# Seven block products in every down unit of an FFN, the down units placed between up units

## The chip, the core and the metric

The kernel runs on one core of a Trainium2 chip: TensorE (PE) multiplies, VectorE (DVE), ScalarE (ACT) and GpSimd (POOL) work element by element, SyncE (SP) queues the transfers. Each engine takes its own instructions in order, and waits on counters (semaphores) that other engines raise. The metric is device time in microseconds of one launch, the median of several runs. The profile is that of one further execution on the chip.

## What is computed

One decoder layer: an RMSNorm, three mixers (a gated MLP, sliding-window attention and an mLSTM), an output projection, and an FFN with a short convolution. There are 512 prompt positions and 8 sample positions, so 520 columns; the model is 2048 wide, the FFN 5632. The change touches the FFN alone:

```python
def conv_ffn(h, w_up, conv_w, conv_b, w_down, buf):
    z = h @ w_up
    T = z.shape[1]
    zp = jnp.concatenate([buf.astype(z.dtype), z], axis=1)
    zc = conv_b + sum(zp[:, j:j + T] * conv_w[j] for j in range(CONV_W))
    g, a = jnp.split(zc, 2, axis=-1)
    y = (jax.nn.silu(g) * a) @ w_down
    return y, zp[:, -(CONV_W - 1):]
```

## The kernel before

Everything is float32. A product is made from a high and a low part of each operand (float32r): weights high times activations high, high times low, low times high. So each block of weights costs three sets of matmuls of 128x128 weights by 260 columns (half of the 520).

A **unit** is 1 MB of weights, loaded into one of two raw slots by one transfer of SP, and used in **pieces** of 128x512. For a piece ACT writes the high part into a ring slot (`whi`, four slots; it waits on `w_used`, which TensorE raises when it is through with the piece four back), POOL subtracts and writes the low part (`wlo`, raising `w_lo`), and TensorE multiplies.

The 5632 FFN columns are cut into 44 tiles, 11 groups of four. A group has eight **up units** u0 to u7 (a gate tile and a value tile for each of four j; 4 pieces of 24 matmuls, 96 in all) and, one group later, four **down units** m = 0 to 3, each for four of the 16 output tiles. Group 0 has no down units of an earlier group; groups 1 to 9 are a hardware loop; the last group is written out, and behind it the down units of its own tiles are done in another way (`down_mm`, line 857, four units e0 to e3).

Up units with an even number fill PSUM banks 0 and 1 (BANK_B), odd ones banks 2 and 3 (BANK_D). VectorE reads the pair (`read`, line 1853: times the norm's root, into `zg` or `za`), copies ten columns of it to `ztail` (line 1856), and this copy raises `z_free`. The next unit but one waits on `z_free` before it writes to the pair. Then come the convolution (`conv`, lines 1866 and 1868), which ACT starts, the gate (line 1879), its high part by ACT and its low part by VectorE.

A down unit multiplies a 512x512 block of `w_down` by 512x520 gated values. In the plain form (m = 0 and 2) that is four pieces of 24 matmuls in banks 4 to 7. In the seven-product form (m = 1 and 3, `SEVEN`) weights and values are seen as 2x2 blocks, and seven products of sums of blocks give what eight would: 7 pieces of 12 matmuls, 84 in all, that write to bank pairs B, D, A, C, B, A, C in turn. VectorE makes the sums of weight blocks (`weight_sum`, line 1817) and adds each product to the outputs that need it (`take_product`; `qacc` holds a part until the end). The low part of the sixth product's weights is made by VectorE (`weight_low`, line 1822), all other low parts by POOL (`up_split` line 2032, `down_split` line 2044).

The order in a group of the loop, before: u0, u1, then m = 0, 1, 2, 3, then u2 to u7. In the last group: u0 to u7, then m = 0 to 3, then e0 to e3. TensorE's order is written out in its block, and the other engines' blocks follow it by hand: ACT by a table of due places (`due`), VectorE by the order of calls in `ffn_group_dve`, SP by `load_after`, which waits until the low parts of the unit two back are made. Functions that the change touches:

Of the kernel before, what the change touches and what calls it, by code (L numbers as in the profile page):

```python
# [27 lines left out]
P = 128  # L28
# [33 lines left out]
SEVEN = (False, True, False, True)  # L62
NS = sum(SEVEN)
PIECES_OF = [PIECES if x else 4 for x in SEVEN]
LOWS_OF = [PIECES - 1 if x else 4 for x in SEVEN]
Q_AT = [sum(PIECES_OF[:m]) for m in range(GC + 1)]
L_AT = [sum(LOWS_OF[:m]) for m in range(GC + 1)]
S_AT = [sum(SEVEN[:m]) for m in range(GC + 1)]
Q_DOWN, L_DOWN = Q_AT[GC], L_AT[GC]
Q_GRP = 4 * U_GRP + Q_DOWN  # L70
L_GRP = 4 * U_GRP + L_DOWN
# [24 lines left out]
def hybrid_layer(nc, io):  # L96
# [143 lines left out]
    P_LOW = 5  # L240
    E_SLOT = [0, 5, 4, 6]

    def down_bank(m, p):

        return PRODUCTS[p][0] if SEVEN[m] else (BANK_A, BANK_C)[p % 2]

    def last_use(m, p):

        for q in range(Q_AT[m] + p - 1, -1, -1):
            m2 = max(x for x in range(GC) if Q_AT[x] <= q)  # L250
            if down_bank(m2, q - Q_AT[m2]) == down_bank(m, p):
                return q
        return None

    def low_index(p):

        return p if p < P_LOW else p - 1

# [104 lines left out]
    sums = fA.take("sums", [P, 3, 4 * P])  # L363
    qacc = fA.take("qacc", [P, 8, NH])
    g_hi = fA.take("g_hi", [P, 2, 8, NH], F32R)
    g_lo = fA.take("g_lo", [P, 2, 8, NH], F32R)
# [127 lines left out]
    def _(pe):  # L494
# [367 lines left out]
        def down_unit(m, q0, l0, low0, ev0, read0, read1):  # L862

            for p in range(PIECES_OF[m]):
                k, bank, last_q = p % 4, down_bank(m, p), last_use(m, p)
                pe.wait_ge(w_hi, q0 + (Q_AT[m] + p + 1))
                if last_q is not None:
                    pe.wait_ge(s("d_ev"), ev0 + (last_q + 1))
                elif bank == BANK_B:
                    pe.wait_ge(z_free, read0)  # L870
                elif bank == BANK_D:
                    pe.wait_ge(z_free, read1)
                for kind, (w, x) in enumerate(((whi, g_hi), (whi, g_lo), (wlo, g_hi))):
                    if kind == 2 and SEVEN[m] and p == P_LOW:
                        pe.wait_ge(s("w_lo_v"), low0 + (S_AT[m] + 1))
                    elif kind == 2:
                        pe.wait_ge(w_lo, l0 + (L_AT[m] + (low_index(p) if SEVEN[m] else p) + 1))
                    for i in range(2):
                        for j in range(2):
                            if SEVEN[m]:  # L880
                                mm = nc.tensor.matmul(ps[:, bank + j, 0:NH], w[:, k, 2 * i + j, :],  # L881
                                                      x[:, i, PRODUCTS[p][1], :],
                                                      start=(kind == 0 and i == 0), stop=(kind == 2 and i == 1))
                                continue
                            for h in range(2):
                                mm = nc.tensor.matmul(ps[:, bank + h, 0:NH], w[:, k, 2 * j + i, :], x[:, i, 2 * j + h, :],  # L886
                                                      start=(kind == 0 and i == 0 and j == 0),
                                                      stop=(kind == 2 and i == 1 and j == 1))
                mm.then_inc(w_used, 1)
# [33 lines left out]
        for j in range(1, GC):  # L923
            up_units(4 * U_FFN + 8 * j, U_FFN, j)
        with pe.Fori(1, NG - 1) as i:
            q0, l0, use0 = i * Q_GRP + Q_FFN, i * L_GRP + L_FFN, i * 8 + U_FFN
            up_units(l0, use0, 0, None, (i, i * Q_DOWN - Q_DOWN))
            pe.wait_ge(s("par_ready"), i + 1)
            pe.wait_ge(s("g_lo"), i * 6)
            begun(pe)  # L930
            for m in range(GC):
                down_unit(m, q0 + 8, l0 + 8, i * NS + (GC - NS), i * Q_DOWN + (2 - Q_DOWN), use0 + 3, use0 + 4)
            begun(pe)
            with pe.Fori(1, GC) as jj:
                pe.wait_ge(s("d_ev"), i * Q_DOWN)
                up_units(l0 + jj * 8 + L_DOWN, use0 + jj * 2, 0)


        def turn_tail():

            pe.wait_ge(z_free, U_FFN + 8 * NG + 2)
            pe.wait_ge(s("d_ev"), Q_DOWN * (NG - 2) + Q_AT[2] + 2 - 2)
            for r in range(2 * FC // TT):
                tails = ztail[:, TT * r:TT * r + TT, :].rearrange("p t s -> p (t s)")
                t = nc.tensor.transpose(ps[0:TROWS, r // 4, (r % 4) * P:(r % 4 + 1) * P], tails, ident[:])
            t.then_inc(s("t_turn"), 1)

        def turn_y(dt):
# [7 lines left out]
            if dt % 4 == 3:  # L956
                q = dt // 4
                if q >= 2:
                    pe.wait_ge(s("y8_read"), q - 1)
# [5 lines left out]
        q0, l0, use0, ev0 = Q_LAST, L_LAST, last * 8 + U_FFN, Q_DOWN * (last - 1) + 2  # L965
        up_units(l0, use0, 0, None, (last, Q_DOWN * (last - 1)))
        for j in range(1, GC):
            up_units(l0 + 8 * j, use0, j)
        pe.wait_ge(s("par_ready"), last + 1)
        pe.wait_ge(s("g_lo"), last * 6)  # L970
        for m in range(GC):
            if m == GC - 1:
                pe.wait_ge(s("t_read"), 2)
            down_unit(m, q0 + 4 * U_GRP, l0 + 4 * U_GRP, NS * (last - 1) + GC, ev0, use0 + 9, use0 + 10)
            if m == 1:
                turn_tail()
        pe.wait_ge(s("g_lo"), last * 6 + GC)
        pe.wait_ge(s("d_ev"), ev0 + Q_DOWN - 1)
        for m in range(GC):
            for k in down_mm(l0 + 4 * U_GRP + L_DOWN + 4 * m, 4 * m):  # L980
                if m == 0 and k == 0:
                    pe.wait_ge(s("d_ev"), ev0 + Q_DOWN)
# [6 lines left out]
    def _(act):  # L989
# [334 lines left out]
        def gated_hi(n, j):  # L1324
            act.wait_ge(s("f_m"), n + 1)
            nc.scalar.activation(g_hi[:, j % 2, 2 * (j // 2):2 * (j // 2) + 2, :], halves(gms[j][:]), ACT.Copy)                .then_inc(s("g_hi"), 1)

        def mixed_hi(n, i):
            act.wait_ge(s("g_mix"), n + 1)
            nc.scalar.activation(g_hi[:, i, 4:8, :], tmix[:], ACT.Copy).then_inc(s("g_hi"), 1)  # L1330
# [5 lines left out]
        def ffn_group_act(q0, pair0, grp, with_down, ends=False):  # L1336
# [4 lines left out]
            downs = (2, 2 + GC) if with_down else ((U_GRP, U_GRP + GC) if ends else (99, 99))  # L1341
            units = GC * 3 if with_down else U_GRP
            if ends:
                units = U_GRP + 2 * GC
            due = {} if with_down or ends else {(1, 3): [(norm_root, 0, 0)]}
            if with_down or ends:
                due.setdefault((1, 1), []).append((mixed_hi, grp * 2 - 1, 1))
            for j in range(GC):
                g = 2 * j + (GC if with_down and j else 0)
                n = n0 + j  # L1350
                if with_down and j == 0:
                    at = (2, 1), (3, 0), (3, 1), (6, 3)
                elif g + 3 <= units:
                    at = (g + 2, 1), (g + 3, 0), (g + 3, 1), (g + 3, 2)
                else:
                    at = (g + 2, 1), (units, 3), (units, 3), (units, 3)
                due.setdefault(at[0], []).append((start_g, n, j))
                due.setdefault(at[1], []).append((start_a, n, j))
                due.setdefault(at[2], []).append((silu, n, j))
                if ends:  # L1360
                    e_at = ((U_GRP + 3, 4 + j) if j < 3 else (U_GRP + GC, 0))
                    due.setdefault(e_at, []).append((last_hi, n, j))
                else:
                    due.setdefault(at[3], []).append((gated_hi, n, j))
                    if j == 2:
                        due.setdefault((g + 3, 3), []).append((mixed_hi, grp * 2, 0))
            at_piece = 4
            back = 0
            for u in range(1, units + (0 if ends else 1)):
                m = u - downs[0] if downs[0] <= u < downs[1] else None  # L1370
                seven = m is not None and SEVEN[m]
                landed = pair0 + 16 * (u // 2)
                for k in range(PIECES if seven else 4):
                    far = back if k < 3 else 0
                    if seven:
                        seven_hi(q0 + (at_piece + far), k, u % 2, landed, grp * (4 * NS) + 4 * (S_AT[m] - NS))
                    else:
                        q_hi(q0 + (at_piece + far), k, u % 2, landed)
                    at_piece += 1
                    if ends and (u, k) == (U_GRP + 3, 0):  # L1380
                        read_tail()
                    for step, n, j in due.get((u, k), []):
                        if step is gated_hi and j == 0 and with_down:
# [887 lines left out]
```

## Time and profile before

| | us |
|---|---|
| median of 3 runs | 2228.49 (2226.58 to 2231.26) |
| the profiled execution | 2225.15 |
| its span, first to last instruction | 2223.4 |
| TensorE matmuls busy in the span | 2196.5 |
| VectorE busy | 1105.3 |
| GpSimd busy | 1027.2 |
| ScalarE busy | 787.9 |
| one FFN group of the loop | 135.75 |

Busy time is summed over the engine's instructions. Matmuls overlap one another, so TensorE's busy time doesn't say at what rate it works; the chain of work that ended last shows for each stretch what the time was spent on.

### The profile page before, as it was taken

How to read it: one execution, taken by the hardware profiler on the slowest of the kernel's cores; microseconds unless marked ns; L12 is line 12 of the kernel's file. 1: busy time of each engine (PE TensorE's matmuls, PEld its weight loads, DVE VectorE, ACT ScalarE, POOL GpSimd, SP SyncE). 2: the span in 40 equal slices, each digit the busy share in tenths (PEclk: the TensorE clock that was granted, in tenths of full speed). 3: DMA queues.
4: the chain of work that ended last, by engine and by line, in shares of the span. 5: the costliest groups of instructions: out<-in, count | busy, mean ns of one | idle time of the engine just before them, and what ended most of it. 6: DMA issues, size and time to landing. Idle time of an engine off the chain costs nothing.

```text
span 2223.4 us, 45330 instructions
## 1 busy us (share of the span) xinstructions
PE 2196.5 (99%) x18098; PEld 2135.1 (96%) x18098; DVE 1105.3 (50%) x1755; ACT 787.9 (35%) x1337; POOL 1027.2 (46%) x788
## 2 busy tenths in 40 slices
PE   8999999989999999999999999999999999999999
PEld 7999888988899999999999999999999999999999
DVE  5122457266643565563645636456464554635364
ACT  5223343245544333333333333333333333333231
POOL 5443333332244445455454645545455464554452
PEclk9999999999999999999999999999999999999999
DMA  7532223642222433323233332333323233233323
GB/s 224 129 94 76 60 68 85 110 144 77 63 82 71 116 95 96 96 75 109 81 98 92 94 96 78 111 94 97 96 83 99 85 97 93 94 94 97 95 86 114
DMA packets 325080, 213.65 MB, mean 96 GB/s; under 512 B 12744, under 2 KB 299441, under 8 KB 324081
## 3 DMA queue, kind: packets, MB, share of 16 engines
q1 hardware_dynamic: 322121, 211.27, 33.8%
q10 hardware_dynamic: 2880, 1.26, 0.3%
q8 instruction: 58, 0.95, 0.2%
q14 instruction: 21, 0.17, 0.0%
HBM read 201.37 MB, written 11.49 MB: 96 GB/s over the span
## 4 chain that ended last, share of the span: by engine, by line
PE 92%; issue 3%; POOL 2%; ACT 1%; DVE 1%; DMA 1%; POOLq 0%; SPq 0%; ACTq 0%
PE ps L510 56%; PE ps L886 10%; PE ps L881 9%; PE ps L758 8%; PE ps L857 2%; POOL wlo L1995 1%; PE ps L797 1%; PE ps L817 1%; PE ps L807 1%; DMA xtok<-in_x_prompt 0%; PE ps L627 0%; ACT act_hi L1028 0%; PE ps L636 0%; PE ps L635 0%; DMA raw<-in_w_in 0%
## 5 line engine op out<-in xcount | busy, mean ns | idle before, releaser
L997 ACT ACTIVATE whi<-raw 128x512 fp32r<-128x512 f32 x632 | 393.4, 630 | 961.8 <-PE ps L510 756.4
L2032 POOL TENSOR_TENSOR wlo<-raw,whi 128x512 fp32r<-128x512 f32 x336 | 452.2, 1350 | 477.1 <-ACT whi L997 475.9
L1995 POOL TENSOR_TENSOR wlo<-raw,whi 128x512 fp32r<-128x512 f32 x200 | 260.0, 1302 | 450.8 <-ACT whi L997 450.8
L510 PE MATMUL ps<-h_hi,whi 128*128 128x260 f32 x2816 | 395.7, 283 | 0.0
L510 PE MATMUL ps<-h_lo,whi 128*128 128x260 f32 x2816 | 394.0, 282 | 0.0
L510 PE MATMUL ps<-h_hi,wlo 128*128 128x260 f32 x2816 | 393.2, 282 | 0.0
L510 PEld LDWEIGHTS ps<-h_hi,whi 128*128 128x128 f32 x2816 | 361.2, 188 | 0.4
L510 PEld LDWEIGHTS ps<-h_lo,whi 128*128 128x128 f32 x2816 | 360.9, 188 | 0.0
L510 PEld LDWEIGHTS ps<-h_hi,wlo 128*128 128x128 f32 x2816 | 360.6, 188 | 0.0
L2044 POOL TENSOR_TENSOR wlo<-raw,whi 128x512 fp32r<-128x512 f32 x140 | 193.4, 1385 | 123.0 <-ACT whi L1322 64.2
L1853 DVE TENSOR_TENSOR za<-ps,rs 128x520 f32<-128x520 f32 x44 | 30.8, 700 | 363.9 <-PE ps L510 363.9
L510 PE MATMUL ps<-act_hi,whi 128*128 128x260 f32 x960 | 141.2, 290 | 0.7 <-POOL wlo L1995 0.7
L510 PE MATMUL ps<-act_lo,whi 128*128 128x260 f32 x960 | 135.3, 283 | 3.8 <-DVE act_lo L1450 2.4
L510 PEld LDWEIGHTS ps<-act_hi,whi 128*128 128x128 f32 x960 | 124.4, 189 | 11.5 <-issue 10.0
L510 PE MATMUL ps<-act_hi,wlo 128*128 128x260 f32 x960 | 134.1, 282 | 0.0
L510 PEld LDWEIGHTS ps<-act_lo,whi 128*128 128x128 f32 x960 | 123.7, 189 | 4.6 <-DVE act_lo L1450 2.8
L510 PEld LDWEIGHTS ps<-act_hi,wlo 128*128 128x128 f32 x960 | 122.9, 188 | 0.0
L2044 POOL TENSOR_TENSOR wlo<-sums,whi 128x512 fp32r<-128x512 f32 x60 | 81.7, 1362 | 86.2 <-ACT whi L1322 86.2
L1322 ACT ACTIVATE whi<-sums 128x512 fp32r<-128x512 f32 x80 | 50.6, 633 | 166.4 <-PE ps L886 76.9
L886 PE MATMUL ps<-g_hi,wlo 128*128 128x260 f32 x640 | 90.4, 284 | 0.0
L881 PE MATMUL ps<-g_lo,whi 128*128 128x260 f32 x560 | 89.9, 283 | 0.0
L881 PE MATMUL ps<-g_hi,whi 128*128 128x260 f32 x560 | 89.6, 282 | 0.1
(358 smaller groups left out, 3141.4 us busy)
## 6 DMA issues: line engine op xcount, KB each, us to landing
raw<-in_w_up SPq DMA_DIRECT2D x88, 1024.0 KB, 5.7
raw<-in_w_down SPq DMA_DIRECT2D x44, 1024.0 KB, 5.0
raw<-in_w_in SPq DMA_DIRECT2D x30, 1024.0 KB, 5.7
raw<-in_w_out SPq DMA_DIRECT2D x64, 256.0 KB, 3.9
x_spill<-xT SPq DMA_DIRECT2D x1, 4160.0 KB, 16.4
xtok<-in_x_prompt SPq DMA_DIRECT2D x4, 1024.0 KB, 8.4
out_y_prompt<-ytok SPq DMA_DIRECT2D x3, 1024.0 KB
xT<-x_spill SPq DMA_DIRECT2D x1, 2860.0 KB, 10.8
```

The source lines that it names most:

```text
L510: mm = nc.tensor.matmul(ps[:, bank + h, 0:NH], w[:, k, c, :], x[:, 4 * c + k, h * NH:(h + 1) * NH], start=(k == 0 and kind == 0 and c == 0 ...
L758: mm = nc.tensor.matmul(ps[:, b + h, 0:NH], w[:, k, c, :], x[:, p, 4 * half + c, h * NH:(h + 1) * NH], start=(half == 0 and kind == 0 and ...
L797: mm = nc.tensor.matmul(ps[:, 4 + r, lo:256], zT[64 * r:64 * r + 64, Z_BQ + u, i * P:(i + 1) * P], keys[:, (i - 1) * P + lo:(i + 1) * P], ...
L857: mm = nc.tensor.matmul(ps[:, b + h, 0:NH], w[:, k, c, :], x[:, h, E_SLOT[c], :], start=(kind == 0 and c == 0), stop=(kind == 2 and c == 3))
L881: mm = nc.tensor.matmul(ps[:, bank + j, 0:NH], w[:, k, 2 * i + j, :], x[:, i, PRODUCTS[p][1], :], start=(kind == 0 and i == 0), stop=(kind ...
L886: mm = nc.tensor.matmul(ps[:, bank + h, 0:NH], w[:, k, 2 * j + i, :], x[:, i, 2 * j + h, :], start=(kind == 0 and i == 0 and j == 0), stop ...
L997: nc.scalar.activation(whi[:, k, :, :], rawq(k, slot), ACT.Copy)\
L1322: nc.scalar.activation(ring(whi, p % 4), down_weights(p, slot), ACT.Copy).then_inc(w_hi, 1)
L1853: tt(halves(z[:, 2:]), pair(bank), halves(rs2[:]), mult).then_inc(s(name), 1)
L1995: nc.gpsimd.tensor_tensor(wlo[:, k, :, :], rawq(k, u), whi[:, k, :, :].bitcast(F32), ALU.subtract).then_inc(w_lo, 1)
L2032: nc.gpsimd.tensor_tensor(wlo[:, k, :, :], rawq(k, u % 2), whi[:, k, :, :].bitcast(F32), ALU.subtract).then_inc(w_lo, 1)
L2044: nc.gpsimd.tensor_tensor(to, src, high.bitcast(F32), ALU.subtract).then_inc(w_lo, 1)
```

## The change

All four down units of ten groups take the seven-product form, and each is set between up units. In the loop the order is `SEQ`, in the last group `SEQ_LAST`. Products use the bank pairs B, D, A, C, B, A, C for m = 0 and 2 and D, B, A, C, D, A, C for m = 1 and 3 (and the former for m = 3 of the last group). So the first two products of a unit write to the two pairs that up units use, the second of them to the pair of the up unit just ahead. POOL makes all low parts, seven for each down unit; VectorE makes none, but four weight sums for each unit (a fourth buffer holds the fourth sum). The third and fourth product are each added to two places by one VectorE operation that reads the PSUM pair twice. The activations' blocks shrink from eight to seven, since the second half of the first two tiles isn't needed by itself. `read`, `conv` and `gate` stay as they are; their order on VectorE, the due places on ACT and the loads on SP follow the new order. In the last group the transposes of the tails stand behind the last down unit.

```diff
-SEVEN = (False, True, False, True)
+SEQ = ("u0", "u1", "d0", "u2", "d1", "u3", "d2", "u4", "d3", "u5", "u6", "u7")
+SEQ_LAST = ("u0", "u1", "d0", "u2", "d1", "u3", "d2", "u4", "u5", "u6", "u7", "d3", "e0", "e1", "e2", "e3")
...
-    PRODUCTS = [(BANK_B, 0), (BANK_D, 5), (BANK_A, 4), (BANK_C, 6), (BANK_B, 2), (BANK_A, 3), (BANK_C, 7)]
-    WEIGHTS = [("a", 0, 0), ("s", 1), ("s", 0), ("s", 2), ("a", 0, 1), ("s", 1), ("a", 1, 1)]
+    BLOCKS = [0, 4, 3, 5, 1, 2, 6]
+    BANKS = [[BANK_B, BANK_D, BANK_A, BANK_C, BANK_B, BANK_A, BANK_C], [BANK_D, BANK_B, BANK_A, BANK_C, BANK_D, BANK_A, BANK_C]]
+    WEIGHTS = [("a", 0, 0), ("s", 1), ("s", 0), ("s", 2), ("a", 0, 1), ("s", 3), ("a", 1, 1)]
...
+        def down_unit(m, q, l, ev0, use0, last=False):
+
+            for p in range(PIECES):
+                k, bank, last_q = p % 4, down_bank(m, p, last), last_use(m, p, last)
+                pe.wait_ge(w_hi, q + (p + 1))
                 if last_q is not None:
                     pe.wait_ge(s("d_ev"), ev0 + (last_q + 1))
-                elif bank == BANK_B:
-                    pe.wait_ge(z_free, read0)
-                elif bank == BANK_D:
-                    pe.wait_ge(z_free, read1)
+                if p == 0 and m == 0:
+                    pe.wait_ge(z_free, use0 + 3)
+                if p == 0 and last and m == 3:
+                    pe.wait_ge(z_free, use0 + 9)
+                if p == 1:
+                    pe.wait_ge(z_free, use0 + (10 if last and m == 3 else m + 4))
...
+        def group_units(seq, q0, l0, ev0, use0, q_at, l_at, last=False):
+
+            for name in seq:
+                u = int(name[1])
+                if name[0] == "d":
+                    down_unit(u, q0 + q_at[name], l0 + l_at[name], ev0, use0, last)
+                    continue
+                if 2 <= u <= 5 and not (last and u == 5):
+                    pe.wait_ge(s("d_ev"), ev0 + (PIECES * (u - 2) + 5))
+                pe.wait_ge(z_free, use0 + (u + 1))
+                up_mm(l0 + l_at[name], 2 * (u % 2))
...
-                tt(down_tiles(m, 0, 1), src, down_tiles(m, 0, 1), add)
-                ins = tt(down_tiles(m, 1, 1), src, down_tiles(m, 1, 1), add)
+                ins = tt(tiles[:, :, :, 1, :], both, tiles[:, :, :, 1, :], add)
...
+            mixed_lo(1, True)
+            read_unit(0)
+            sums_of(0)
+            conv(n0, 0, 0)
+            read_unit(1)
+            products(0)
+            sums_of(1)
+            conv(n0, 1, 0)
+            gate(n0, 0)
+            read_unit(2)
+            products(1)
+            sums_of(2)
+            conv(n0 + 1, 0, 1)
+            read_unit(3)
+            products(2)
+            if not ends:
+                sums_of(3)
+            conv(n0 + 1, 1, 1)
+            gate(n0 + 1, 1)
+            read_unit(4)
...
+            products(3)
+            split_of(0)
+            split_of(1)
+            read_unit(5)
+            gate_of(2)
+            split_of(2)
+            read_unit(6)
+            read_unit(7)
+            gate_of(3)
+            split_of(3)
...
+        def down_split(q, slot):
+
+            for p in range(PIECES):
                 k = p % 4
+                pool.wait_ge(w_hi, q + (p + 1))
+                nc.gpsimd.tensor_tensor(ring(wlo, k), down_weights(p, slot), ring(whi, k).bitcast(F32),
+                                        ALU.subtract).then_inc(w_lo, 1)
```

## Rows read from the trace of the kernel before

**Rows 1.** The page: busy time by engine, and the chain's shares by engine.

```profile
PE 2196.5 (99%) x18098; PEld 2135.1 (96%) x18098; DVE 1105.3 (50%) x1755; ACT 787.9 (35%) x1337; POOL 1027.2 (46%) x788
...
PE 92%; issue 3%; POOL 2%; ACT 1%; DVE 1%; DMA 1%; POOLq 0%; SPq 0%; ACTq 0%
```

**Rows 2.** The chain in order of time, one group: start us, us, what.

```profile
1232.75 11.52 PE ps L886 x96
1244.26 10.05 PE ps L881 x84
...
1275.87 80.35 PE ps L510 x672
```

**Rows 3.** Timeline, all engines, up unit to down unit: start us, us, instruction [idle before].

```profile
1232.59 1.13 PE L886 MATMUL ps<-g_hi,whi 128*128 128x260 f32 x8
1232.79 0.63 ACT L997 ACTIVATE whi<-raw 128x512 fp32r<-128x512 f32 x1 [2.24 <-PE ps L510]
1232.79 0.70 DVE L1853 TENSOR_TENSOR za<-ps,rs 128x520 f32<-128x520 f32 x1 [8.89 <-PE ps L510]
...
1233.49 1.31 POOL L2044 TENSOR_TENSOR wlo<-raw,whi 128x512 fp32r<-128x512 f32 x1 [1.58 <-ACT whi L997]
...
1233.75 1.08 DVE L1856 COPY ztail<-za 128x10 f32 x1 [0.27 <-DVE za L1853]
```

**Rows 4.** The same view where an up unit follows an up unit.

```profile
1298.66 1.12 PE L510 MATMUL ps<-h_hi,whi 128*128 128x260 f32 x8
...
1299.57 1.29 POOL L2032 TENSOR_TENSOR wlo<-raw,whi 128x512 fp32r<-128x512 f32 x1 [1.58 <-ACT whi L997]
...
1299.83 1.06 DVE L1856 COPY ztail<-za 128x10 f32 x1 [0.27 <-DVE za L1853]
```

**Rows 5.** Line 2044 over the span: ns min/median/max, first and last start us.

```profile
L2044 POOL TENSOR_TENSOR wlo<-raw,whi x140: 1278/1298/1759, 817.9 to 2156.3; 128x512 fp32r<-128x512 f32 x140
```

**Rows 6.** Line 1897 over the span, same columns.

```profile
L1897 DVE TENSOR_TENSOR g_lo<-tmix,g_hi x20: 1241/1242/1245, 793.9 to 2036.0; 128x1040 fp32r<-128x1040 f32 x20
```

**Rows 7.** One group by stretch: us, then PE, PEld, DVE, ACT, POOL busy, clock, DMA.

```profile
1220.47:1356.22 135.75, 135.75 (x1138) 135.58 (x1138) 71.36 (x104) 45.85 (x74) 70.71 (x52) 1.00 0.32 93
```

**Rows 8.** Timeline, weight sums beside low parts in down unit m = 2.

```profile
1257.86 0.68 DVE L1817 TENSOR_TENSOR sums<-raw 128x512 f32<-128x512 f32 x1
...
1257.95 1.75 POOL L2044 TENSOR_TENSOR wlo<-raw,whi 128x512 fp32r<-128x512 f32 x1 [0.34 <-ACT whi L1322]
...
1258.57 1.67 DVE L1817 TENSOR_TENSOR sums<-sums,raw 128x512 f32<-128x512 f32 x1
```

**Rows 9.** DMA issues: destination, queue, count, KB each, median us to landing.

```profile
raw<-in_w_up SPq DMA_DIRECT2D x88, 1024.0 KB, 5.7
raw<-in_w_down SPq DMA_DIRECT2D x44, 1024.0 KB, 5.0
```

**Rows 10.** Lines 1856 and 1853 over the span: ns min/median/max, starts.

```profile
L1856 DVE COPY ztail<-zg x44: 173/1092/1193, 729.2 to 2105.6; 128x10 f32 x36, 128x10 f32<-128x10 f32 x8
L1856 DVE COPY ztail<-za x44: 173/1071/1193, 733.0 to 2117.0; 128x10 f32 x36, 128x10 f32<-128x10 f32 x8
...
L1853 DVE TENSOR_TENSOR za<-ps,rs x44: 699/700/701, 732.1 to 2116.1; 128x520 f32<-128x520 f32 x44
```

**Rows 11.** Timeline of VectorE, a short copy.

```profile
1223.56 0.34 DVE L1856 COPY ztail<-zg 128x10 f32 x1 [0.24 <-DVE zg L1853]
```

**Rows 12.** Timeline ahead of the down units of the last group's own tiles.

```profile
2162.41 1.15 DVE L1901 TENSOR_TENSOR g_lo<-gm,g_hi 128x520 fp32r<-128x520 f32 x1
...
2163.61 0.86 PE L857 MATMUL ps<-g_hi,whi 128*128 128x260 f32 x5 [3.23 <-DVE g_lo L1901]
```

**Rows 13.** The chain in order of time, at the same place.

```profile
2163.61 6.02 PE ps L857 x48
```

**Rows 14.** By stretch, in and after that wait; columns as in the seventh group.

```profile
2160.00:2164.00 4.00, 0.77 (x7) 0.56 (x6) 3.55 (x5) 1.15 (x2) 4.00 (x3) 1.00 0.57 221
2164.00:2170.00 6.00, 6.00 (x52) 6.00 (x52) 1.04 (x2) 0.97 (x2) 1.99 (x2) 1.00 0.54 178
```

More of the change, by code:

```diff
@@ L61, with starts @@
 PIECES = 7
-SEVEN = (False, True, False, True)
[L63 to L71, printed above, removed]
+LOWS = PIECES
+SEQ = ("u0", "u1", "d0", "u2", "d1", "u3", "d2", "u4", "d3", "u5", "u6", "u7")
+SEQ_LAST = ("u0", "u1", "d0", "u2", "d1", "u3", "d2", "u4", "u5", "u6", "u7", "d3", "e0", "e1", "e2", "e3")
+def starts(seq, seven):
+    at, total = {}, 0
+    for name in seq:
+        at[name] = total
+        total += seven if name[0] == "d" else 4
+    return at, total
+Q_AT, Q_GRP = starts(SEQ, PIECES)
+L_AT, L_GRP = starts(SEQ, LOWS)
+QL_AT, _ = starts(SEQ_LAST, PIECES)
+LL_AT, _ = starts(SEQ_LAST, LOWS)
+EV_GRP = PIECES * GC
 Q_FFN = 4 * U_FFN + 4 * U_GRP - Q_GRP
@@ L873, in down_unit @@
                 for kind, (w, x) in enumerate(((whi, g_hi), (whi, g_lo), (wlo, g_hi))):
[L874 to L877, printed above, removed]
+                    if kind == 2:
+                        pe.wait_ge(w_lo, l + (p + 1))
                     for i in range(2):
[L879 to L888, printed above, removed]
@@ L889, in down_unit @@
+                        for g in range(2):
+                            mm = nc.tensor.matmul(ps[:, bank + g, 0:NH], w[:, k, 2 * i + g, :], x[:, i, BLOCKS[p], :],
+                                                  start=(kind == 0 and i == 0), stop=(kind == 2 and i == 1))
                 mm.then_inc(w_used, 1)
@@ L957, in turn_y @@
                 q = dt // 4
+                pe.wait_ge(s("t_read"), 2)
                 if q >= 2:
@@ L1340, in ffn_group_act @@
             n0 = grp * GC
[L1341 to L1364, printed above, removed]
@@ L1365, in ffn_group_act @@
                     if j == 2:
-                        due.setdefault((g + 3, 3), []).append((mixed_hi, grp * 2, 0))
+                        due.setdefault((g + 3, 3), []).append((mixed_hi, 0, 0))
             at_piece = 4
             back = 0
-            for u in range(1, units + (0 if ends else 1)):
-                m = u - downs[0] if downs[0] <= u < downs[1] else None
-                seven = m is not None and SEVEN[m]
+            for u in range(1, len(seq)):
+                m = int(seq[u][1]) if seq[u][0] == "d" else None
@@ L1379, in ffn_group_act @@
                     at_piece += 1
-                    if ends and (u, k) == (U_GRP + 3, 0):
+                    if ends and (u, k) == (12, 1):
                         read_tail()
-                    for step, n, j in due.get((u, k), []):
-                        if step is gated_hi and j == 0 and with_down:
-                            act.wait_ge(w_used, q0 + (8 + Q_DOWN + 4))
-                        step(n, j)
-                back = 1 if seven else 0
+                    for step, x, j in due.get((u, k), []):
+                        step(grp * 2 + x if step is mixed_hi else n0 + x, j)
@@ L1388, in _ @@
+                back = 0 if m is None else 1
         n_group = 0
@@ L1806, in take_product @@
             ins.then_inc(s("d_ev"), 1)
-        def weight_sum(made, m, i, landed):
-            if i == 0:
-                dve.wait_ge(raw_in[m % 2], landed)
-            else:
-                dve.wait_ge(s("s_made"), made + (4 * S_AT[m] + i))
-            a11, a12, a21, a22 = (raw_block(m % 2, r, k) for r in range(2) for k in range(2))
-            s1, s2, s3 = (four(sums[:, x, :]) for x in range(3))
-            to, x, y, op = ((s1, a21, a22, add), (s2, s1, a11, sub), (s3, a11, a21, sub), (s2, a12, s2, sub))[i]
-            tt(to, x, y, op).then_inc(s("s_made"), 1)
@@ L1819, in weight_low, with weight_sums @@
-        def weight_low(q0, m):
-            dve.wait_ge(w_hi, q0 + (Q_AT[m] + P_LOW + 1))
-            tt(ring(wlo, P_LOW % 4), down_weights(P_LOW, m % 2), ring(whi, P_LOW % 4).bitcast(F32), sub)                .then_inc(s("w_lo_v"), 1)
-        def after_product(q0, ev0, made, raw0, m, p):
-            take_product(q0, ev0, m, p)
-            if SEVEN[m] and p == 1:
-                weight_sum(made, m, 3, None)
-            if SEVEN[m] and p == 2:
-                weight_low(q0, m)
-            if m + 1 < GC and SEVEN[m + 1] and p == PIECES_OF[m] - 4:
-                for i in range(3):
-                    weight_sum(made, m + 1, i, raw0 + 16 * ((m + 1) // 2))
+        def weight_sums(made, m, slot, landed):
+            a11, a12, a21, a22 = (raw_block(slot, r, k) for r in range(2) for k in range(2))
+            s1, s2, s3, s4 = (four(sums[:, x, :]) for x in range(4))
+            dve.wait_ge(raw_in[slot], landed)
+            for i, (to, x, y, op) in enumerate(((s1, a21, a22, add), (s2, s1, a11, sub), (s3, a11, a21, sub), (s4, a12, s2, sub))):
+                if i in (1, 3):
+                    dve.wait_ge(s("s_made"), made + (4 * m + i))
+                tt(to, x, y, op).then_inc(s("s_made"), 1)
@@ L1838, in ffn_group_dve, with products, sums_of @@
             n0 = grp * GC
-            made = grp * (4 * NS) - 4 * NS
-            ev0 = grp * Q_DOWN + (2 - Q_DOWN)
-            raw0 = pair0 + 16 * (U_GRP // 2 if ends else 1)
-            qd = q0 + (4 * U_GRP if ends else 8)
+            made = grp * (4 * GC) - 4 * GC
+            ev0 = grp * EV_GRP + (2 - EV_GRP)
+            q_at = QL_AT if ends else Q_AT
+            seq = SEQ_LAST if ends else SEQ
+            def products(m, between={}):
+                for p in range(PIECES):
+                    take_product(q0 + q_at[f"d{m}"], ev0 + PIECES * m, m, p, ends)
+                    if p in between:
+                        between[p]()
+            def sums_of(m):
+                at = seq.index(f"d{m}")
+                weight_sums(made, m, at % 2, pair0 + 16 * (at // 2))
             def then(ins):
@@ new lines, in read_unit, with gate_of, split_of @@
+            def read_unit(u):
+                off = q_at[f"u{u}"] if with_down or ends else 4 * u
+                read(n0 + u // 2, u % 2, off, u // 2)
+            def gate_of(j):
+                conv(n0 + j, 0, j)
+                conv(n0 + j, 1, j)
+                gate(n0 + j, j)
+            def split_of(j):
+                lo(n0 + j, j)
+                if j >= 2:
+                    mix(j - 2)
+                if j == 2:
+                    mixed_lo(0, False)
+            if not (with_down or ends):
+                for j in range(GC):
+                    read_unit(2 * j)
+                    read_unit(2 * j + 1)
+                    gate_of(j)
+                    split_of(j)
+                return told[0]
@@ L1946, in _ @@
             m = e // 4
-            if e % 4 == 0 and SEVEN[m]:
+            if e % 4 == 0:
                 for r, h in ((0, 1), (1, 0), (1, 1)):
@@ L2178, in up, with load_after @@
                 return [cols_of(w_up, col + j * P), cols_of(w_up, col + (FF + j * P))]
[L2180 to L2190 removed]
+            def load_after(seq, at, l_at):
+                name, older = seq[at], seq[at - 2]
+                u = int(name[1])
+                unit = up(u // 2)[u % 2] if name[0] == "u" else down_of(col if name[0] == "e" else col - GC * P, u)
+                sp.wait_ge(w_lo, split + 4 + l_at[older] + (LOWS if older[0] == "d" else 4))
+                sp.dma_start(unit_dst(at % 2, name[0] != "u"), unit).then_inc(raw_in[at % 2], 16)
             if not with_down:
```

233 lines of the change are left out of this document (94 added, 139 removed).

## The prediction

> **What bounds the kernel now.** I read the page first: TensorE (PE) is busy 99% of the span, GpSimd (POOL) 46%, and the chain that ended last is 92% TensorE [rows 1]. A busy share proves little, so next I read that chain in order of time for one FFN group [rows 2]: down units of 11.52 and 10.05 us, the pair once more, then 672 matmuls in 80.35 us, one unbroken run with no step of another engine between them. In a group the time is matmuls times pitch, 80.35 / 672 = 0.1196 us each, and nothing else sets it. So every matmul left out is a gain, and every wait newly put into TensorE's queue is a loss, since no idle time is there to absorb it. The third view is the timeline of all engines at the border between two units [rows 3, 4], because the change moves borders.
>
> **What is removed.** Two of the four down units (m = 0 and 2) fall from 96 to 84 matmuls. By the chain a unit of 96 takes 11.52 us and one of 84 takes 10.05 us [rows 2]: 1.47 us each. Ten groups have such down units (nine of the loop, and the last), two units each: 20 x 1.47 = 29.4 us less on TensorE, all of it on the path.
>
> **What is added beside the path.** POOL makes 28 low parts of down weights in a group where it made 20, at a median of 1.30 us [rows 5]. A down unit needs 7 x 1.30 = 9.1 us of POOL against 10.05 us of matmuls, and the up unit behind it four in 11.5 us; four ring slots lie between the two engines. I cost it at nothing; the cover is 0.95 us a unit, gone if each low part took the longest duration seen, 1.76 us (12.3 us a unit).
>
> VectorE (DVE) has 32 product operations a group instead of 28; eight of them add a PSUM pair to two places (1040 elements: no row has that form; I take 1.24 us from the 1040-element operation [rows 6], and 0.70 us, the read of 520 elements [rows 3], as the floor). It makes eight more weight sums and two low parts less. VectorE is busy for 71.36 of the 135.75 us of a group, ACT, which gets six more high parts of 0.63 us, for 45.85 [rows 7]. A weight sum takes 0.68 us, or 1.67 us where POOL interferes [rows 8]. The same row shows POOL's 1.75 us where VectorE interferes. The Trainium skill, page "GPSIMD Engine Reference", section "Engine selection", would send such two-input work to VectorE, GpSimd being about two times slower. The rows have that ratio (1.30 to 0.68 us), but by the rows the slower engine still fits under the matmuls and the sum gets nothing; by the page's advice POOL would be what a down unit waits for, which is rival D. Weight loads land 5.0 to 5.7 us after issue [rows 9]. The load two units on goes out when a down unit's last low part is made (below: 7.5 us into it), so it lands about 2 us into the next up unit, ahead of its first use 3 us in. Cost nothing; without that cover ACT and then TensorE would wait for it.
>
> **What is moved, and the wait that it adds.** Before, the down units stood behind one another, and banks 0 to 3, which up units fill, came into use a whole unit after the last up unit. Now each down unit directly follows an up unit, and its second product (p = 1) writes to the bank pair that this up unit has only just finished. TensorE waits there for the count z_free, which VectorE raises at the end of a tiny copy (ztail, line 1856) behind its read of the pair (line 1853). All later matmuls are queued behind that wait. I call S the start of the first matmul of the following unit, and read the border that exists already [rows 3]. S = 1232.59. The read starts at S + 0.20 and takes 0.70; the copy is issued at S + 1.16. But at S + 0.90 POOL has begun a low part, whose high part ACT made as soon as the last ring slot came free (S + 0.20 to 0.83). The copy of ten elements then lasts 1.08 us and ends at S + 2.24, just behind POOL's end at S + 2.21. Another border has the same picture [rows 4]: S = 1298.66, POOL ends at S + 2.20, the copy at S + 2.23. Over the 88 copies the medians are 1.07 and 1.09 us and the shortest 0.17 us, while the read beside them is never held (0.70 us) [rows 10]: a copy normally waits for POOL. The Trainium skill, page "GPSIMD Engine Reference", section "Key points", speaks against this change here: GpSimd shares its SBUF interfaces with VectorE and contends with its instructions in a two-port mode or with two SBUF inputs. The trace agrees (1.08 us against 0.17); by the rule alone the new wait would lie anywhere between the bounds below, by the row it is the value that I take.
>
> In the changed kernel the same happens at each such border: ring slot 3 comes free with the up unit's last piece, ACT has nothing else queued there, the sums are ready, and POOL begins the low part of product 3 at S + 0.90. So z_free comes at S + 2.24. How soon TensorE restarts: VectorE released line 857 at 2162.41 + 1.15 = 2163.56 [rows 12], and its 48 matmuls ended at 2169.63 [rows 13]; 47 pitches and a last matmul of 0.28 us are 5.91 us, so the first began at 2163.72, 0.16 us after the release. Product 1 starts at S + 2.40. Product 0 has 12 matmuls, 1.44 us. The new wait is 2.40 - 1.44 = 0.96 us, four times a group, 40 times in all: 38.4 us. Bounds: with the shortest copy (S + 1.16 + 0.17) 0.05 us, 2 us in all; with the one copy of 0.34 us [rows 11] 0.22 us, 9 us in all; held by POOL but with no restart cost 0.80 us, 32 us; upward 1.1 us, 44 us, if the restart takes twice as long. I take 0.96, since the very border that recurs shows it.
>
> What is late next? With product 1 at S + 2.40, products end at 3.84, 5.3, 6.7, 8.2, 9.6 and 11.0. VectorE adds product 0 by 3.6, product 2 by 6.8 and product 3 by 8.2, so the banks that products 4, 5 and 6 use again are read at least 1.3 us ahead; product 4 is read at 9.1, before the next up unit takes that bank at 11.0. Low parts of products 4, 5 and 6 (a piece's end + 0.2 + 0.7 + 1.3) are done at 3.7, 6.1 and 7.5. No second wait. In the up unit behind, VectorE has the last add, four sums, half or all of a convolution's taps and often a gate: done some 11 us in if POOL meets each sum, against 11.7 us when the read is due. A read up to 1 us late costs nothing, because POOL holds the copy anyway. I add nothing, and up to 10 us for the range.
>
> **The end.** The last group keeps TensorE's wait for the low parts of the last gate, 3.23 us [rows 12]. There VectorE now has, from S of the last down unit, read and copy (2.24), two adds (1.3), taps (2.0), gate (0.8), four single adds (2.6), two double ones (2.5) and four low parts of about 1.0: 15.4 us, against 7 x 1.44 + 0.96 + 0.9 for the transposes of the tails = 11.9 us on TensorE. A wait of 3.5 to 4.6 us replaces 3.2: I add 1 us, with -1 and +3 as bounds. The clock costs nothing: in and after that wait the granted clock is 1.00 [rows 14], its 2.4 GHz level, and the new waits are shorter.
>
> **Sum.** -29.4 + 38.4 + 1.0 = +10.0 us. On the profiled execution's own 2225.15 us (span 2223.4) that gives 2235.2. The median of the runs shown is 3.3 us above that execution, so I predict 2238.5 us.
>
> **Rivals.**
> A (faster): the copy isn't held at the new border, because POOL's low part of product 3 falls elsewhere or ACT is late with its high part. Wait 0.22 us: -29.4 + 9 + 1 = -19 us, 2209. For it: short copies exist [rows 10, 11]. Against it: the medians, and that nothing stands ahead of ACT there. It decides from a copy end before S + 1.28, where the wait is zero.
> B (faster): product 1 doesn't wait, and the whole gain arrives: -28 us, 2200. Against it: VectorE can't begin to read before S + 0.20 [rows 3, 4].
> C (slower still): VectorE reaches the read 2.5 us late in the two up units of a group whose gap also holds a gate, 1.5 us beyond what POOL hides: 20 x 1.5 = 30 us more, 2269. For it: the sum of 1.67 us [rows 8]. Against it: the 11 us above.
> D (slower still): POOL is the bound in down units: 7 x 1.76 = 12.3 us against 11.0, 1.3 us in 40 units, 52 us more, 2291. Against it: the median of 1.30 us.
>
> **How the numbers follow.** Chances: forecast 0.72, A 0.10, B 0.04, C 0.10, D 0.04. The forecast's own range is a wait of 0.80 to 1.1 us with the bounds of the end and of late reads, -29.4 + 32 - 1 = +2 to -29.4 + 44 + 3 + 10 = +28 us: 2230 to 2256. It holds 0.72; I go up into C to 2264, and down to 2226 for the spread of the runs. A measurement of this kernel tells about 0.2% (4.5 us) from no change. A and B are faster: 0.14. Within 0.2% lie the lowest tenth of the forecast and mixtures of it with A: 0.10. Slower: 0.76.
>
> **What would show it.** Right: a wait of TensorE of about 1 us at the second product of every down unit, 40 in all, ended by VectorE's ztail copy, which itself ends as POOL's instruction ends; down units of 84 matmuls that take about 11.0 us; an unchanged pitch of 0.12 us. Wrong: an unbroken chain (B), copies of 0.2 to 0.4 us at those borders (A), a read begun late (C), waits for POOL's low parts (D).

## The result, and the profile after

The changed kernel takes 2255.59 us (median of 4 runs, 2254.55 to 2256.06), the kernel before 2228.43 us beside it: a ratio of 1.012, with a 95% interval of 1.0103 to 1.0138. It is 27 us slower, where 10 us were forecast. The direction and the wait that I had argued from are there; a second loss of nearly the same size as the error was in no term of the sum.

The waits of TensorE in the changed kernel, longest first among those of the FFN (line waited at <- what ended it: us in total, times, longest us). Line 884 is a down unit, 514 an up unit, 861 the down units of the last group's own tiles:

```profile
PE ps L884 <- DVE ztail L1844: 23.6, 36, 0.7
PE ps L514 <- issue: 13.4, 8, 1.9
...
PE ps L861 <- DVE g_lo L1892: 3.6, 1, 3.6
...
PE ps L884 <- ACT whi L1321: 3.2, 4, 0.8
```

The first row is the forecast wait: 36 times in the nine groups of the loop. The last row has the four of the last group, at the same place in the unit; the view names ACT, whose high part ended at nearly the same moment, but in e2 below, where only VectorE's count comes earlier, none of the four is left, so it is the same wait. Together 40. The second row was not forecast: eight times, once at each return of the loop, TensorE stands still and no other engine releases it.

The chain in order of time, one group and the return behind it (start us, us, what), to be read against [rows 2]:

```profile
1241.06 0.71 DVE za L1841
...
1242.03 1.06 DVE ztail L1844
1243.08 0.04 issue
1243.13 8.88 PE ps L884 x72
1252.01 11.49 PE ps L514 x96
...
1264.46 1.08 DVE ztail L1844
1265.54 0.04 issue
1265.58 8.88 PE ps L884 x72
1274.47 11.49 PE ps L514 x96
...
1319.37 34.43 PE ps L514 x288
1353.80 1.85 issue
1355.65 13.28 PE ps L514 x96
```

Where one unbroken run of matmuls stood, VectorE's read and copy now stand inside every down unit. From 1252.01 to 1274.47 an up and a down unit take 22.46 us; less 11.49 the down unit takes 10.97 us, and without a wait it takes 10.05 [rows 2]: 0.92 us each, 36.8 us for 40. At the bottom is the other loss: 1.85 us of "issue" (nothing that the profile shows was waited for) between u7 and the next group's u0, and the up unit behind it takes 13.28 us instead of 11.7.

The timeline at the border of that first wait (all engines), against [rows 3]:

```profile
1240.86 0.65 PE L884 MATMUL ps<-g_hi,whi 128*128 128x260 f32 x4
1241.06 0.63 ACT L1321 ACTIVATE whi<-sums 128x512 fp32r<-128x512 f32 x1 [2.23 <-PE ps L514]
1241.06 0.70 DVE L1841 TENSOR_TENSOR za<-ps,rs 128x520 f32<-128x520 f32 x1 [3.18 <-PE ps L514]
...
1241.77 1.27 POOL L2063 TENSOR_TENSOR wlo<-sums,whi 128x512 fp32r<-128x512 f32 x1 [1.57 <-ACT whi L1321]
...
1242.03 1.05 DVE L1844 COPY ztail<-za 128x10 f32 x1 [0.27 <-DVE za L1841]
...
1243.13 0.75 PE L884 MATMUL ps<-g_hi,whi 128*128 128x260 f32 x4 [0.66 <-DVE ztail L1844]
```

With S = 1240.86 it is the forecast, step by step: the read at S + 0.20, POOL's low part from S + 0.91 to 2.18, the copy from S + 1.17 to 2.22. TensorE runs again at S + 2.27, where the sum had S + 2.40. Of the 0.92 us that a wait costs, the views of waits count only this idle time, 0.66 us; the rest lies in the run behind it, which needs 8.88 us for 72 matmuls, where 72 pitches of 0.1196 us are 8.61.

The granted clock behind the gap at 1353.80, by stretch (us, then PE, PEld, DVE, ACT, POOL busy, clock, DMA):

```profile
1353.80:1355.65 1.85, 0.00 (x1) 0.01 (x1) 1.54 (x2) 1.45 (x2) 1.10 (x1) 1.00 0.00 0
1355.65:1357.70 2.05, 2.05 (x12) 2.05 (x13) 2.02 (x7) 0.11 (x1) 0.16 (x1) 0.71 0.21 34
1357.70:1360.00 2.30, 2.30 (x13) 2.30 (x12) 2.23 (x4) 0.53 (x1) 0.00 (x0) 0.52 0.98 351
```

The clock goes to its lower level (1.2 GHz; 0.5 of full speed) soon after TensorE starts again, and only 25 matmuls run in 4.4 us. In this profile that happens behind two of the eight gaps, 1.55 us each; behind the other six the up unit takes 11.73 us, as here in the chain:

```profile
1494.01 1.47 issue
1495.48 11.73 PE ps L514 x96
```

What was read from memory for instructions: the queue over the whole span, and in one group (1354 to 1492 us); packets, MB, share:

```profile
q8 instruction: 149, 2.44, 0.5%
```

```profile
q8 instruction: 10, 0.16, 0.5%
```

Over the kernel before the same queue moved 58 packets, 0.95 MB, and none at all in a group.

### The profile page after: what moved, and what is told of

It is laid out like the page before. It is cut to its first block, busy times and chain, and to the rows that moved or that the text cites. A ratio compares the mean times of both kernels' runs of the same rounds, so it can differ in the third digit from the quotient of the medians.

```text
span 2252.7 us, 45262 instructions
## 1 busy us (share of the span) xinstructions
PE 2185.0 (97%) x17858; PEld 2113.8 (94%) x17858; DVE 1335.1 (59%) x1861; ACT 823.7 (37%) x1397; POOL 1145.0 (51%) x868
## 3 DMA queue, kind: packets, MB, share of 16 engines
HBM read 201.37 MB, written 11.49 MB: 94 GB/s over the span
## 4 chain that ended last, share of the span: by engine, by line
PE 88%; DVE 4%; issue 4%; POOL 2%; ACT 1%; DMA 1%; DVEq 0%; POOLq 0%; SPq 0%; ACTq 0%
PE ps L514 56%; PE ps L884 16%; PE ps L762 8%; PE ps L861 2%; DVE ztail L1844 2%; POOL wlo L2018 1%; PE ps L801 1%; PE ps L821 1%; PE ps L811 1%; DVE za L1841 1%; DVE zg L1841 1%; DMA xtok<-in_x_prompt 0%; PE ps L631 0%; ACT act_hi L1027 0%; PE ps L640 0%
## 5 line engine op out<-in xcount | busy, mean ns | idle before, releaser
L2055 POOL TENSOR_TENSOR wlo<-raw,whi 128x512 fp32r<-128x512 f32 x336 | 464.5, 1390 | 363.5 <-ACT whi L996 352.0
L996 ACT ACTIVATE whi<-raw 128x512 fp32r<-128x512 f32 x552 | 342.7, 630 | 734.1 <-PE ps L514 478.9
L2018 POOL TENSOR_TENSOR wlo<-raw,whi 128x512 fp32r<-128x512 f32 x200 | 260.1, 1302 | 450.8 <-ACT whi L996 450.8
L514 PE MATMUL ps<-h_hi,whi 128*128 128x260 f32 x2816 | 397.5, 283 | 13.4 <-issue 13.4
L2063 POOL TENSOR_TENSOR wlo<-sums,whi 128x512 fp32r<-128x512 f32 x160 | 210.8, 1318 | 208.9 <-ACT whi L1321 208.9
L1321 ACT ACTIVATE whi<-sums 128x512 fp32r<-128x512 f32 x160 | 101.3, 633 | 307.6 <-PE ps L514 256.7
L884 PE MATMUL ps<-g_hi,whi 128*128 128x260 f32 x1120 | 183.8, 286 | 26.8 <-DVE ztail L1844 23.6
L884 PEld LDWEIGHTS ps<-g_hi,whi 128*128 128x128 f32 x1120 | 153.0, 188 | 35.2 <-DVE ztail L1844 31.1
L2063 POOL TENSOR_TENSOR wlo<-raw,whi 128x512 fp32r<-128x512 f32 x120 | 170.6, 1422 | 25.2 <-ACT whi L1321 19.6
L884 PE MATMUL ps<-g_lo,whi 128*128 128x260 f32 x1120 | 180.3, 283 | 0.0
L884 PE MATMUL ps<-g_hi,wlo 128*128 128x260 f32 x1120 | 179.0, 282 | 0.0
L884 PEld LDWEIGHTS ps<-g_lo,whi 128*128 128x128 f32 x1120 | 153.6, 188 | 0.0
L884 PEld LDWEIGHTS ps<-g_hi,wlo 128*128 128x128 f32 x1120 | 153.2, 188 | 0.0
```

What stands on the lines that cost most here:

```text
L514: mm = nc.tensor.matmul(ps[:, bank + h, 0:NH], w[:, k, c, :], x[:, 4 * c + k, h * NH:(h + 1) * NH], start=(k == 0 and kind == 0 and c == 0 ...
L884: mm = nc.tensor.matmul(ps[:, bank + g, 0:NH], w[:, k, 2 * i + g, :], x[:, i, BLOCKS[p], :], start=(kind == 0 and i == 0), stop=(kind == 2 ...
L996: nc.scalar.activation(whi[:, k, :, :], rawq(k, slot), ACT.Copy)\
L1321: nc.scalar.activation(ring(whi, p % 4), down_weights(p, slot), ACT.Copy).then_inc(w_hi, 1)
L2018: nc.gpsimd.tensor_tensor(wlo[:, k, :, :], rawq(k, u), whi[:, k, :, :].bitcast(F32), ALU.subtract).then_inc(w_lo, 1)
L2055: nc.gpsimd.tensor_tensor(wlo[:, k, :, :], rawq(k, u % 2), whi[:, k, :, :].bitcast(F32), ALU.subtract).then_inc(w_lo, 1)
```

## The experiments

**Theory.** Two losses. P: POOL's instruction holds the tail copy, the copy holds z_free, and z_free holds TensorE, 40 x 0.92 us. F: the change writes out what was an inner loop of TensorE (three turns over a pair of up units); the group loop's body grows from 744 to 1104 matmuls, no longer stays with the engine, and is read again in every group, with a gap at each return. **Rivals.** Q: the copy's time has nothing to do with POOL. S: the gap is a wait for another engine that the profile doesn't show, from the new order of the work. G: the cost of a body grows with its length.

**e1: TensorE's loop folded, order and work unchanged.**

```diff
+            with pe.Fori(0, 2) as jj:
+                q, l, use, ev = q0 + jj * 22, l0 + jj * 22, use0 + jj * 2, ev0 + jj * 14
...
+                up_mm(l + L_AT["u1"], 2)
...
+                rolled_down(0, q + Q_AT["d0"], l + L_AT["d0"], ev, use)
...
+                up_mm(l + L_AT["u2"], 0)
+                rolled_down(1, q + Q_AT["d1"], l + L_AT["d1"], ev, use)
+            group_units(SEQ[9:], q0, l0, ev0, use0, Q_AT, L_AT)
```

> The changed kernel with only TensorE's instructions of the group loop folded: up unit, down unit, up unit, down unit become an inner loop of two turns, so the loop's body holds 744 matmuls (as before the change) and not 1104; the work and the order of all engines are the same. Theory F: the gap of 1.4 to 1.9 us at each of the 8 returns to the loop's head is TensorE waiting for its own instructions, which are read again from memory because the body has become too long to stay (10 instruction packets in a group after the change, none before). Then the gaps vanish (13.4 us), with them the slower refill behind them (2 us) and the two groups in which the granted clock fell behind the gap (3.1 us): 2255.6 - 18.5 = 2237 us, and the instruction queue moves about 0.95 MB instead of 2.44 MB. Rival S: the gap is a wait for another engine that the profile does not show (the order of the work at the end of a group); then it stays, 2255 us. The Trainium skill, page Runtime: NRT & Kernel Launch, section Instruction fetch mechanics, states a room of 128 KiB for TensorE's instructions, 2048 of them, and a stall at a branch whose target is not held; it is on the side of F.

Measured: 2239.31 us (2239.18 to 2240.85), 1.0048 of the kernel before (1.0032 to 1.0065). Instruction queue over the span, and the chain over the return of the loop:

```profile
q8 instruction: 58, 0.95, 0.2%
```

```profile
1035.18 8.88 PE ps L903 x72
1044.05 45.91 PE ps L514 x384
```

The four up units u5, u6, u7 and the next u0 are again one run of 384 matmuls, 45.91 us, across the branch. 16 us are gone with nothing changed but the form of TensorE's program: F, not S. In the profiled executions the difference is 15.1 us, though e1 begins u1 of the loop's first turn 3.3 us later, at 817.37 us against 814.10 (between 100 and 720 us its granted clock is 0.98, against 0.99); from there on the difference is 18.4 us, where 18.5 were expected. The other loss is as it was (36 waits on the ztail copy, 23.6 us). And 2239 us is almost the time that I had forecast for the whole change: the forecast is right for a kernel without the second loss.

**e5 and e4: the kernel before with its inner loop written out, wholly and by one turn.** The first (e5, whose edit is shown) has a body of 1128 matmuls, the second (e4) of 936; e4 keeps an inner loop, of two turns.

```diff
-            with pe.Fori(1, GC) as jj:
+            for jj in range(1, GC):
                 pe.wait_ge(s("d_ev"), i * Q_DOWN)
...
```

> The kernel before, where only TensorE's inner loop over the last three pairs of up units is written out, so that the body of the group loop holds 1128 matmuls instead of 744; nothing else is changed, and no down unit is moved. Theory F: a gap of 1.4 to 1.9 us at each of 8 returns, and some groups with a lower clock behind it: 2228.4 plus 13 to 20 us, 2241 to 2249 us, with about ten more instruction packets a group. Rival S: no change, 2228 us, since the order of the work at the end of a group is that of the kernel before.

Measured: 2247.55 us (2246.84 to 2249.07), 1.0082 of the kernel before (1.0065 to 1.0099). Its instruction queue, and TensorE's wait:

```profile
q8 instruction: 149, 2.44, 0.5%
```

```profile
PE ps L510 <- issue: 13.1, 8, 1.9
```

So the order of the work is not needed for the gap: the old kernel gets all of it, 18 us, from what its loop's body holds alone. S falls. Behind three of its eight gaps the up unit takes 13.26 us, at the lower clock.

> The kernel before with one of the three turns of TensorE's inner loop written out, so that the body of the group loop holds 936 matmuls, between the 744 that left no gap and the 1104 and 1128 that left one at each return. A test of how the cost grows. Theory F as a limit (a body either stays or is read again): if 936 matmuls with their weight loads and waits still fit, no gap and 2228 to 2230 us; if they don't, the whole gap of 1.4 to 1.9 us in 8 returns and 2241 to 2248 us. Rival G, a cost that grows with the length of the body: about half of the 18 us, 2237 us. The Trainium skill, page Runtime: NRT & Kernel Launch, section Instruction fetch mechanics, gives room for 2048 instructions; 936 matmuls and weight loads are 1872, and the waits decide.

Measured: 2249.22 us (2247.82 to 2250.44), 1.0085 (1.0068 to 1.0101): the whole loss, 19.5 us, with half of the added length. TensorE's waits, and the chain at three returns:

```profile
PE ps L510 <- issue: 10.3, 6, 1.9
...
PE ps L510 <- DVE ztail L1858: 4.2, 2, 2.1
```

```profile
939.88 1.89 issue
...
1217.40 1.66 issue
...
1494.66 1.82 issue
```

The second row has the two returns that the first leaves out: the view puts them down to a tail copy that ended just before, but in the kernel before, with the same waits, TensorE runs on there. It is a limit, not a slope: G falls, and the limit lies between 744 and 936 matmuls in a body. Nor is it the missing inner loop that makes the gap, since e4 still has one. The Trainium skill, page "Runtime: NRT & Kernel Launch", section "Instruction fetch mechanics", gives TensorE room for 2048 instructions and names a stall at a taken branch whose target isn't in the current window of two pages, 256 instructions each. The runs differ from that window: 744 matmuls with their weight loads are 1488 instructions, and the branch back over them costs nothing. That the room is the limit is not shown: 936 matmuls and weight loads are 1872, still under 2048, and how much the waits and the loop's own instructions add was not counted. Where exactly the limit lies was not tried.

**e2: the tails from PSUM.** The changed kernel; the ten columns are made again from PSUM, where the copy read SBUF.

```diff
-                nc.vector.tensor_copy(ztail[:, bass.ds(tail(half, j), 1), :].rearrange("p a n -> p (a n)"), z[:, T:])\
-                    .then_inc(z_free, 1)
+                tt(ztail[:, bass.ds(tail(half, j), 1), :].rearrange("p a n -> p (a n)"), ps[:, bank + 1, NH - S - 2:NH],
+                   rs2[:, N - S - 2:N], mult).then_inc(z_free, 1)
```

> The changed kernel, where the ten tail columns are no longer copied from SBUF but made a second time from PSUM by a multiplication of ten columns, which raises z_free in the copy's place; all waits and the order stay, TensorE's loop is the long one. Theory P: the copy lasts 1.05 us because GpSimd's low part holds VectorE's way to SBUF, and an operation with a PSUM input isn't held. Then it lasts 0.1 to 0.25 us, z_free comes 0.8 us earlier, the 40 waits of 0.92 us shrink to 0 to 0.15 us: 2255.6 less 31 to 37 us, 2219 to 2225 us. Rival Q: the latency of the chain read, semaphore, copy, semaphore is what TensorE waits for, or small operations last 1 us whatever they read; then the waits stay above 0.6 us and the time above 2242 us.

Measured: 2217.5 us (2215.66 to 2225.8), 0.9959 of the kernel before (0.9944 to 0.9973), 1.5 us under the expected range. The operation over the span (ns min/median/max), and the chain:

```profile
L1844 DVE TENSOR_TENSOR ztail<-ps,rs x88: 168/169/172, 730.8 to 2141.2; 128x10 f32 x72, 128x10 f32<-128x10 f32 x16
```

```profile
1232.17 10.11 PE ps L884 x84
1242.28 11.47 PE ps L514 x96
1253.76 10.09 PE ps L884 x84
1263.85 11.47 PE ps L514 x96
```

With POOL at work as before, the same ten columns take 0.17 us at most, and the down units run through in 10.1 us. The 38 us that it saves are the 36.8 of the waits and about 1.5 us at the end, where the first 48 matmuls of line 861 take 6.07 us and not 7.57: the clock falls 6 us earlier there, in the last down unit, ahead of a wait for VectorE that hides it. Both things that Q put forward here fall: a small operation isn't long in itself, and the chain of semaphores isn't what TensorE waits for. Whether it is POOL that holds the copy is asked by e6.

**e6: POOL's instruction halved.** Folded loop, the copy as in the change; only the low part of product 3 is made in two instructions.

```diff
-                nc.gpsimd.tensor_tensor(ring(wlo, k), down_weights(p, slot), ring(whi, k).bitcast(F32),
-                                        ALU.subtract).then_inc(w_lo, 1)
+                parts = [slice(0, 1), slice(1, 2)] if p == 3 else [slice(0, 2)]
+                for part in parts:
+                    low = nc.gpsimd.tensor_tensor(ring(wlo, k)[:, part], down_weights(p, slot)[:, part],
+                                                  ring(whi, k).bitcast(F32)[:, part], ALU.subtract)
+                low.then_inc(w_lo, 1)
```

> The changed kernel with TensorE's folded loop (2239.3 us), and GpSimd makes the low part of each down unit's product 3 in two instructions of 256 elements instead of one of 512; VectorE's copy, its order and all waits stay as they are. Theory P: the copy is held until the GpSimd instruction that runs ends. With S the start of the down unit, the first half runs from S + 0.90 to about S + 1.58 (0.65 to 0.7 us each, half of 1.30), the copy, issued at S + 1.16, ends at about S + 1.62 and not at S + 2.23, and the wait falls from 0.92 to 0.3 us: 40 x 0.6 = 24 us less, 2215 us (2211 to 2222). If GpSimd's second half gets in first, the wait stays and the time is 2239 us. Rival Q (the copy's length has nothing to do with the length of GpSimd's instruction): 2239 us.

Measured: 2216.61 us (2214.87 to 2219.54), 0.9938 of the kernel before (0.9921 to 0.9954), 22.7 us less than e1. The timeline at a border (S = 1233.51), and the chain:

```profile
1234.42 1.43 POOL L2097 TENSOR_TENSOR wlo<-sums,whi 128x256 fp32r<-128x256 f32 x2 [1.02 <-ACT whi L1353]
...
1234.68 0.50 DVE L1876 COPY ztail<-za 128x10 f32 x1 [0.27 <-DVE za L1873]
```

```profile
1234.68 0.52 DVE ztail L1876
1235.20 0.04 issue
1235.24 8.90 PE ps L903 x72
1244.14 11.49 PE ps L514 x96
```

The copy now ends 0.52 us after its issue, not 1.06 (0.51 to 0.55 us at the 36 borders of the loop, where the chain of the changed kernel has 1.05 to 1.09), with nothing of VectorE's changed: its length follows that of POOL's instruction. The two halves together run from S + 0.91 to S + 2.34, and the copy ends at S + 1.67, so it gets in between them. That settles P against Q.

**e3: folded loop, and z_free raised ahead of the copy.** The bank pair is free as soon as VectorE has read it; the copy needs only SBUF.

```diff
                 dve.wait_ge(s(name), n + 1)
+                dve.sem_inc(z_free)
...
-                    .then_inc(z_free, 1)
+                    .then_inc(s("z_tail"), 1)
```

> The changed kernel with the folded loop of TensorE and, in addition, z_free raised by VectorE's sequencer as soon as the read of the PSUM pair is done, ahead of the tail copy; the tails have a semaphore of their own for the transposes at the end. If F and P account for all of the loss, both parts add up: 2255.6 - 18.5 - 36.8 = 2200 us, faster than both kernels, with down units of 10.05 us and an unbroken chain in the groups. If a third cause takes part of the 29 us that the left out matmuls should bring (a slower pitch, weight sums late), it stays above 2205 us and shows in the chain.

Measured: 2200.35 us (2199.57 to 2201.05), 0.9873 of the kernel before (0.9856 to 0.9889). The chain:

```profile
1024.83 10.05 PE ps L903 x84
1034.89 45.91 PE ps L514 x384
1080.80 0.60 PE ps L924 x8
1081.40 11.68 PE ps L514 x96
```

Down units take 10.05 us, the return is crossed in one run, and the kernel beats both: 29.0 us under the kernel before, 55 under the change. So the matmuls left out are worth what the sum said, and the two losses account for what became of it.

## Why the prediction was right and wrong, point by point

The profiled executions differ by 29.3 us in their spans (2252.7 against 2223.4). By the chains: -29.4 for the matmuls, +36.8 for 40 waits, +15.3 for eight returns (13.4 of gaps, and 0.24 us each until the run is at its pitch again: 11.73 us for a u0 that follows a gap, 11.49 for an up unit in a run), +4.6 for three stretches at the lower clock, +0.4 for the longer wait before line 861. That is 27.7; 1.6 us are not assigned.

- **What bounds the kernel.** Right: TensorE's queue, with no slack for a new wait.
- **What is removed.** Right: -29.4 in the sum; e3 gives 29.0.
- **Beside the path.** Right. POOL's low parts keep a median of 1.29 to 1.30 us, and no wait of TensorE in the FFN's down and up units names them. The PSUM operation of 1040 elements, which had no row, takes 1.24 us (line 1795), as taken from the SBUF one. VectorE's weight sums waited 29 times for a load, 0.9 us at most, and none of that reached TensorE.
- **The wait.** The mechanism is right in each step, and the size nearly: 0.92 us against 0.96, 36.8 us against 38.4. e2 and e6 show that POOL's instruction is what sets the copy's end. Only the 0.16 us of restart is not what the sum calls it: the first matmul begins 0.05 us after the release, in [rows 12] as here, and the rest is the slow start of the run behind, which the sum took in because it was worked out back from that run's end.
- **What failed** is the end of the first step: that matmuls times pitch set the time in a group, "and nothing else sets it". It holds for the kernel before and was carried over to the changed one. The part on what is moved went through banks, counts, queues and loads; it did not say that u2 to u7 had been two units of instructions run three times, and are now written out. That costs 15.3 us in gaps and restarts, and no rival had it: C, D, A and B all turn on a wait for another engine. The signs stood in the profile (an instruction queue that moved 0.95 MB for the whole program, and nothing in a group) and in the diff (an inner loop of TensorE that disappears).
- **The clock costs nothing.** Wrong by 4.6 us. I had one wait of 3.2 us with the clock at 1.00 behind it [rows 14]. In the changed kernel the clock fell behind two of eight gaps, and behind the wait of 3.6 us before line 861, where 48 matmuls took 7.57 us instead of 6.02 [rows 13]:

```profile
2191.23 7.57 PE ps L861 x48
```

- **The end.** Sized right apart from that: a wait of 3.59 us for 3.23.
- **Rivals.** A fell with the copies' medians of 1.05 and 1.07 us, B with the chain, C since each wait begins from a read at S + 0.20, D as above.

The sum with both missing terms (10.0 + 15.3 + 4.6, less 1.6 for the wait's size and 0.6 for the end) is +27.7 us; measured, by medians, +27.2. That 2255.59 us lies inside the range that I gave, 2226 to 2264, is luck: its upper part was there for late reads and rival C, which did not come, and not for a loop that is read again.

## What to carry to other kernels

Where a change rearranges a hardware loop, count the instructions of each engine's body before and after, and look whether the instruction queue moves anything while the loop runs: a body that stayed may stop staying, all at once, and here every return then cost 1.4 to 2.1 us on TensorE, with a risk of the lower clock behind it. A semaphore that frees a PSUM bank belongs on the operation that reads the bank, not on a later small one that happens to be convenient; a copy of ten columns lasted 1.05 us behind a GpSimd instruction here. And a loss measured by removing it (e1, e2) and by adding it to the other kernel (e5) leaves little to argue.

## What the runs showed of the hardware that was not expected

A loop body of 744 matmuls on TensorE returns to its head without a gap and without instruction packets; bodies of 936, 1104 and 1128 matmuls return with gaps of 1.4 to 2.1 us and ten or eleven packets (0.16 to 0.18 MB) in a group, with no trend from 936 up (19.5 and 18.2 us lost with 936 and 1128).

Behind such gaps the granted clock fell to 0.5 in two of eight cases of the changed kernel, in one of e2, in three of e4 and in three of e5. Of these 32 gaps none of the 17 that lasted up to 1.70 us had it behind it, and nine of the 15 that lasted 1.76 us or more. But the length of the gap alone does not decide it: in the changed kernel it fell behind gaps of 1.85 and 1.91 us and not behind others of 1.86 and 1.91 us, and in the kernel before it did not fall behind a wait of 3.23 us. What decides it stays open.
